# Gated product stored four chunks side by side, one transfer for each convolution stack, halo in two parts

**Profiler page.** The page is one execution under the profiler, slowest core; times in us unless marked ns, Lnnn a source line. Parts: engine busy times, 40 slices in busy tenths (PEclk is TensorE's granted clock), DMA queues, the critical chain, the costliest instruction groups (busy, mean ns, idle before and its releaser), DMA issues.

```text
span 3419.8 us, 48422 instructions; the slowest of 8 cores (3386.5 to 3419.8 us)
## 1 busy us (share of the span) xinstructions
PE 3316.8 (97%) x17631; PEld 1508.6 (44%) x17631; DVE 1188.8 (35%) x1902; ACT 1076.6 (31%) x1796; POOL 534.7 (16%) x471
## 2 busy tenths in 40 slices
PE   7999889999999999999999999999999999899998
PEld 2444335444444443444444444444444444344443
DVE  2113443542332245353142135535233224535322
ACT  3112363342121236253221124535312113625211
POOL 0002040222100204031120012112211010403101
PEclk8899899999999999999999999999999999999999
DMA  9547877576661244223243137222236124522211
GB/s 208 145 98 177 187 170 151 125 193 148 185 197 55 100 129 124 77 72 124 88 161 124 59 117 174 84 76 92 97 115 191 60 88 131 134 74 75 75 60 70
DMA packets 104231, 411.17 MB, mean 120 GB/s; under 512 B 12480, under 2 KB 53696, under 8 KB 72384
## 3 DMA queue, kind: packets, MB, share of 16 engines
q1 hardware_dynamic: 47376, 300.25, 25.1%
q0 software_dynamic: 9504, 63.97, 11.5%
q10 hardware_dynamic: 47120, 43.86, 5.9%
HBM read 386.99 MB, written 85.00 MB: 138 GB/s over the span
## 4 chain that ended last, share of the span: by engine, by line
PE 86%; DVE 4%; issue 3%; ACT 3%; DMA 2%; ACTq 1%; DVEq 0%; POOL 0%; POOLq 0%; SPq 0%
PE ps L86 85%; DVE sb_big L95 2%; ACTq L124 1%; ACT L92 1%; DVE sb_xnT L98 1%; DMA sb_sreg<-a 1%; ACT sb_tmpf L92 1%; DMA a<-sb_big 0%; DMA sb_hT<-x 0%; ACT root L92 0%; PE ps L89 0%; ACT sb_big L92 0%; DVE sb_bst L115 0%; DMA sb_wslots<-w 0%; PE root L86 0%
## 5 line engine op out<-in xcount | busy, mean ns | idle before, releaser
L86 PE MATMUL ps<-sb_xnT,sb_wslots 128*128 128x512 bf16 x8192 | 1840.3, 385 | 45.3 <-DVE sb_tmpf L95 24.7
L86 PEld LDWEIGHTS ps<-sb_xnT,sb_wslots 128*128 128x128 bf16 x8192 | 806.5, 99 | 1029.8 <-issue 149.9
L86 PE MATMUL ps<-sb_big,sb_wslots 128*128 128x512 bf16 (+1 forms) x5520 | 1087.4, 355 | 6.1 <-DVE sb_big L98 3.2
L86 PEld LDWEIGHTS ps<-sb_big,sb_wslots 128*128 128x128 bf16 x5520 | 493.3, 98 | 577.9 <-issue 10.2
L95 POOL TENSOR_TENSOR sb_accq<-sb_accq,sb_sqf 128x512 f32<-128x512 f32 x267 | 339.9, 1273 | 1829.0 <-ACT sb_sqf L92 1816.0
L95 DVE TENSOR_TENSOR sb_big<-ps,sb_tmpf 128x512 bf16<-128x512 f32 x416 | 287.0, 692 | 968.7 <-PE ps L86 887.5
L92 ACT ACTIVATE sb_tmpf<-ps 128x512 f32<-128x512 f32 x352 | 209.3, 597 | 891.7 <-PE ps L86 891.4
L92 ACT ACTIVATE sb_tmpf<-ps,sb_vecs 128x512 f32<-128x512 f32 x256 | 174.7, 688 | 397.7 <-PE ps L86 386.9
L92 ACT ACTIVATE sb_sqf<-sb_hT 128x512 f32<-128x512 f32 x215 | 135.3, 629 | 511.0 <-DVE sb_hT L98 403.2
L86 PE MATMUL ps<-sb_wslots,sb_xnT 128*128 128x512 bf16 x1024 | 229.8, 383 | 13.0 <-DVE sb_big L95 9.6
L98 DVE SCALAR_TENSOR_TENSOR sb_hT<-ps,sb_hT 128x512 f32<-128x512 f32 x128 | 88.4, 691 | 429.3 <-PE ps L86 429.3
(11 more groups left out here) (95 smaller groups left out, 1144.4 us busy)
## 6 DMA issues: line engine op xcount, KB each, us to landing
sb_wslots<-wscratch SPq DMA_DIRECT2D x138, 1024.0 KB, 4.8
sb_wslots<-w POOLq DMA_DIRECT2D x50, 1024.0 KB, 14.7
wscratch<-sb_wslots SPq DMA_DIRECT2D x46, 1024.0 KB, 11.7
sb_sreg<-a ACTq DMA_DIRECT2D x256, 135.0 KB, 5.4
sb_wslots<-wscratch SPq DMA_DIRECT2D x48, 704.0 KB, 4.0
sb_sreg<-x SPq DMA_DIRECT2D x12, 2048.0 KB, 11.5
sb_hT<-x SPq DMA_DIRECT2D x32, 512.0 KB, 7.5
y<-sb_hT SPq DMA_DIRECT2D x32, 512.0 KB, 9.9
```

The source lines that it names most:

```text
L86: return Ins(self.e and self.e.matmul(out, lhsT, rhs, start=start, stop=stop))
```

**Old kernel.**

- time, median of 3 runs: 3401.96 us (3400.08 to 3404.28)
- profiled execution, its own time: 3421.33 us
- span of its slowest core: 3419.8 us
- TensorE (PE) busy: 3316.8 us, 97%
- VectorE (DVE) busy: 1188.8 us, 35%
- ScalarE (ACT) busy: 1076.6 us, 31%
- GpSimd (POOL) busy: 534.7 us, 16%
- stack loads (sb_sreg<-a): 256 transfers of 135.0 KB, 5.4 us to landing
- packets of ScalarE's DMA queue: 47120, 43.86 MB

**Task.**

```python
h = x + 0.5 * swiglu(rms_norm(x), w_gu1, w_down1)
p = rms_norm(h) @ w_in + b_in
a_val, a_gate, b_u, b_v, g_a, g_b = split(p)
a = a_val * sigmoid(a_gate)                    # the gated product
a = causal_depthwise_conv(a, conv_w, width=31) + conv_b
y_a = silu(layer_norm(a)) @ w_a_out
y_b = (gelu(b_u) * spatial_gating(layer_norm(gelu(b_v)))) @ w_b_out
h = h + (sigmoid(g_a) * y_a + sigmoid(g_b) * y_b) @ w_out
h = h + cross_attention(rms_norm(h), rms_norm(mem))
h = h + 0.5 * swiglu(rms_norm(h), w_gu2, w_down2)
y = rms_norm(h)
```

**Change tried.** The gated product is kept, in SBUF and in DRAM, with the four chunks of a half (u) interleaved: for each token four neighbouring bf16 values, one for each of four chunks. Four stores of a chunk become one store of four chunks. The channels are permuted on the host (conv_order), so that block b of 32 partitions, with the four chunks as g, makes one convolution chunk; a stack is then loaded by one transfer with rows of 4320 bytes, where four transfers with rows of 1080 bytes did it, and the matmuls of the convolution read it with a step of four elements. The halo's gated product is masked and stored in two parts. The temporaries of the halo get a ring of four buffers of their own. At the start the load of the second tile of x waits for the seventh sum of squares of the first tile, where it waited for the first weight slot, and the roots and normalisations of ffn1 stand elsewhere in the lists of ScalarE and VectorE. The normalisation of tile 1 for the cross-attention comes after both halves of mp.

```diff
@@ -177,6 +178,11 @@
 
 MADE = ("mp", "vw")
 ONCE = ("k", "vv", "wq", "wo")
+
+
+def shifted(rows):
+
+    return bass.AP(tensor=rows.tensor, offset=rows.offset, ap=[[4, 4]] + [list(a) for a in rows.ap])
 
 
 def weight_plan():
@@ -218,7 +224,8 @@
     w_d = dram_in("w", [len(cast), P, SLOT])
     y_d = nc.dram_tensor("y", [NH, P, DC * TT], F32, kind="ExternalOutput").ap()
     scratch = nc.dram_tensor("wscratch", [len(kept), P, SLOT], BF16, kind="Internal").ap()
-    a_d = nc.dram_tensor("a", [DC, P, HALO + NH * TT], BF16, kind="Internal").ap()
+
+    a_d = nc.dram_tensor("a", [2, P, HALO + NH * TT, 4], BF16, kind="Internal").ap()
 
     def sb(name, shape, dt):
         return es.enter_context(nc.sbuf_tensor("sb_" + name, list(shape), dt))
@@ -241,6 +248,7 @@
     eps = sb("eps", [P, 2], F32)
     warm = sb("warm", [P, 2], F32)
     sqb = sb("sqb", [P, TT], BF16)
+    tmpH = sb("tmpH", [P, NTMPH, HALO], F32)
     tmpf = sb("tmpf", [P, NTMP, TT], F32)
     sqf = sb("sqf", [P, NSQ, TT], F32)
     accq = sb("accq", [P, 2, TT], F32)
@@ -265,10 +273,11 @@
     xn_H = bigb[:, 23040:23296].rearrange("p (c n) -> p c n", n=HALO)
     hid_H = bigb[:, 23296:24000].rearrange("p (j n) -> p j n", n=HALO)
     sq_H = bigb[:, 24000:24256].rearrange("p (c n) -> p c n", n=HALO)
-    a_H = bigb[:, 24256:24512].rearrange("p (c n) -> p c n", n=HALO)
+    a_H = bigb[:, 24256:24512].rearrange("p (u n g) -> p u n g", u=2, g=4)
 
 
     vm = bigb[:, 0:8192].rearrange("p (h c n) -> p h c n", h=2, c=DC)
+    am = bigb[:, 0:8192].rearrange("p (h u n g) -> p h u n g", h=2, u=2, g=4)
     cacc = big[:, 4096:12288].rearrange("p (h c n) -> p h c n", h=2, c=DC)
     caccb = bigb[:, 8192:24576].rearrange("p (h c n) -> p h c n", h=2, c=DC)
     gv = big[:, 4096:12288].rearrange("p (h t n) -> p h t n", h=2, t=4)
@@ -278,7 +287,7 @@
 
 
     sregb = sreg[:, :].bitcast(BF16)
-    stack = sregb[:, 0:NSTACK * 4 * SCOLS].rearrange("p (r g n) -> p r g n", g=4, n=SCOLS)
+    stack = sregb[:, 0:NSTACK * 4 * SCOLS].rearrange("p (r n g) -> p r n g", g=4, n=SCOLS)
     xs = sreg[:, 0:4096].rearrange("p (c n) -> p c n", n=TT)
     memx = sreg[:, 0:2048].rearrange("p (c n) -> p c n", n=NMEM)
     memn = sregb[:, 4096:6144].rearrange("p (c n) -> p c n", n=NMEM)
@@ -291,9 +300,8 @@
     p_sgb = sreg[:, 768:1280]
     p_wsb = sregb[:, 2560:3072].rearrange("p (g s) -> p g s", s=P)
     tmpb = tmpf[:, :, :].bitcast(BF16)
-    tmp_H = big[:, 12256:12288]
-
-    banks, tmps, sqs = Ring(NBANK), Ring(NTMP), Ring(NSQ)
+
+    banks, tmps, sqs, tmpHs = Ring(NBANK), Ring(NTMP), Ring(NSQ), Ring(NTMPH)
     roots = [Ring(1), Ring(1)]
     bank, tmp_at, sq_at = banks.at, tmps.at, sqs.at
 
@@ -332,9 +340,9 @@
     h_in = [[count("h_in%d_%d" % (h, q), 16) for q in range(4)] for h in range(2)]
     y_out = [[count("y_out%d_%d" % (h, q), 16) for q in range(4)] for h in range(2)]
     xs_in = count("xs_in", 16)
-    a_out = [count("a_out%d" % i, 16) for i in range(16)]
+    a_out = [[count("a_out%d_%d" % (h, u), 16) for u in range(2)] for h in range(2)]
     stack_in = [count("stack_in%d" % i, 16) for i in range(NSTACK)]
-    landed = {k: count("landed_" + k, 16) for k in ("vecs", "vb", "prep", "xh", "mem", "ah")}
+    landed = {k: count("landed_" + k, 16) for k in ("vecs", "vb", "prep", "xh", "mem", "ah0", "ah1")}
 
 
     before = {}
@@ -541,11 +549,11 @@
                                  None, late)
                         r = stack_no(n, c)
                         b = banks.open(pe, (n, "mix", "conv", c), act_step, (n, "conv", "sq", c))
-                        pe.wait_ge(stack_in[r % NSTACK], (n, c, 3))
+                        pe.wait_ge(stack_in[r % NSTACK], (n, c))
                         for q in range(8):
                             for g in range(4):
                                 m = pe.matmul(psum[b][32 * g:32 * g + 32, :], wc[:, 4 * cc + g, q, :],
-                                              stack[:, r % NSTACK, g, 4 * q:4 * q + TT], q == 0, q == 7)
+                                              stack[:, r % NSTACK, 4 * q:4 * q + TT, g], q == 0, q == 7)
                         m.then_inc(group, (n, "mix", "conv", c))
                         b = banks.open(pe, (n, "mix", "s", c), dve_step, (n, "mix", "m", c))
                         for tc in range(4):
@@ -745,6 +753,8 @@
                     act_root(0, "ffn1")
             act.wait_ge(landed["xh"], 0)
             act.activation(sq_H, h_H, AF.Square).then_inc(act_step, ("H", "ffn1", "sq", 7))
+            act_root(1, "ffn1")
+            act_root("H", "ffn1")
 
         def act_ffn(p, t):
             what = "ffn" + t
@@ -755,9 +765,7 @@
                         for sub in range(2):
                             j = 2 * jj + sub
                             if n == "H":
-                                if j > 0:
-                                    act.wait_ge(dve_step, ("H", what, "hid", j - 1))
-                                out = tmp_H
+                                out = tmpH[:, tmpHs.open(act, (n, what, j), dve_step, (n, what, "hid", j)), :]
                             else:
                                 out = tmpf[:, tmps.open(act, (n, what, j), dve_step, (n, what, "hid", j)), :]
                             act.wait_ge(group, (n, what, "g", j))
@@ -767,9 +775,6 @@
                                     act_root(2 * p + 1, "ffn2")
                                 elif p > 0:
                                     act_root(2 * p - 1, "fin")
-                            if p == 0 and t == "1" and n == 0 and j == 1:
-                                act_root(1, "ffn1")
-                                act_root("H", "ffn1")
                             if t == "2" and p + 1 < NPAIR and iu in (1, 3):
                                 act_square(2 * p + 2 + (iu == 3), "ffn1", j % 4 + 4 * (n % 2))
                     if t == "2" and p + 1 < NPAIR and n == 2 * p and iu in (2, 4):
@@ -786,45 +791,48 @@
                         act_root(n, nxt)
 
         def act_sig(n, ps_name, label, bias, c, free):
-            out = tmp_H if n == "H" else tmpf[:, tmps.open(act, (n, "mix", label, c), dve_step, (n, "mix", free, c)), :]
-            if n == "H" and c > 0:
-                act.wait_ge(dve_step, ("H", "mix", free, c - 1))
+            if n == "H":
+                out = tmpH[:, tmpHs.open(act, (n, "mix", label, c), dve_step, (n, "mix", free, c)), :]
+            else:
+                out = tmpf[:, tmps.open(act, (n, "mix", label, c), dve_step, (n, "mix", free, c)), :]
             act.wait_ge(group, (n, "mix", ps_name, c))
             act.activation(out, ps_of(n, "mix", ps_name, c), AF.Sigmoid, bias=vcol(bias + c)).then_inc(act_step, (n, "mix", label, c))
 
         def act_glu(p):
+            waiting = None
             for iu in range(2):
                 for n in halves(p, True):
                     for c in range(4 * iu, 4 * iu + 4):
                         act_sig(n, "ag", "asig", V_BIN + 8, c, "a")
-                        if n != "H" and c > 4 * iu:
-                            act_store_a(n, c - 1)
+                        if c == 4 * iu + 1 and waiting is not None:
+                            act_store_a(*waiting)
                         if n == 2 * p and c == 0:
                             act_root(2 * p + 1, "mix")
-                    if n != "H":
-                        act_store_a(n, 4 * iu + 3)
+                    waiting = (n, iu)
                     if n == 0 and iu == 0:
                         act_root("H", "mix")
-            if p == 0:
-                act.wait_ge(dve_step, ("H", "mix", "mask"))
-                act.dma_start(a_d[:, :, 0:HALO].rearrange("c p n -> p c n"), a_H).then_inc(landed["ah"], 0)
-
-        def act_store_a(n, c):
-            r = stack_no(n, c)
-            act.wait_ge(dve_step, (n, "mix", "a", c))
-            act.dma_start(a_d[c, :, HALO + n * TT:HALO + (n + 1) * TT], vm[:, n % 2, c, :]).then_inc(a_out[r % 16], r)
+            act_store_a(*waiting)
+
+        def act_store_a(n, u):
+
+            if n == "H":
+                act.wait_ge(dve_step, ("H", "mix", "mask", u))
+                act.dma_start(a_d[u, :, 0:HALO, :], a_H[:, u]).then_inc(landed["ah%d" % u], 0)
+            else:
+                act.wait_ge(dve_step, (n, "mix", "a", 4 * u + 3))
+                act.dma_start(a_d[u, :, HALO + n * TT:HALO + (n + 1) * TT, :], am[:, n % 2, u]).then_inc(a_out[n % 2][u], (n, u))
 
         def act_stack(r):
 
             n, c = stack_order[r]
-            act.wait_ge(a_out[r % 16], r)
+            u, b = c // 4, c % 4
+            act.wait_ge(a_out[n % 2][u], (n, u))
             if n > 0:
-                act.wait_ge(a_out[stack_no(n - 1, c) % 16], stack_no(n - 1, c))
-            if n == 0:
-                act.wait_ge(landed["ah"], 0)
-            for j in range(4):
-                act.dma_start(stack[32 * j:32 * j + 32, r % NSTACK, :, :],
```

(58 more changed lines are left out.)

**Effect.** Run time went up by 2.6%.

The changed kernel took 3491 us (its undisturbed runs lie between 3489.2 and 3493.7 us) against 3401 us (3401.1, with a fourth run of the kernel before): a ratio of 1.0263, with a 95% interval of 1.0243 to 1.0284. It is slower by about 90 us. Some executions, of the kernel before as well, had one or both dies at a clearly lower granted clock; every comparison here is between executions without that.

The account below looks back on a forecast made before the run. TensorE, busy 97% of the span, was taken to bound the kernel, so only shorter waits help. Terms 9.6 + 2 + 4 + 5 + 4 + 3 + 3 = 30.6 us gave 3371 us, between 3352 and 3402 us.

Parts of the forecast that it names:

- The step that failed in the prediction: Convolution on TensorE: a group's 32 matmuls stay at 1.91 us though the moving operand is read with a step of 8 bytes.
- the rival: Convolution: the 8-byte step slows the 64 groups by half, +61 us, time 3432 us; chance about one in six.
- four streams reading at once: Convolution matmuls: 32 take 1.91 us together, four streams at once; the slower-read risk of +61 us was set there.
- The 9.60 us in the v projection: First pair, TensorE's wait before the second half of the v projection: all 9.60 us go.
- The step from fewer issues to a free ScalarE: First pair: four stack-load issues replace sixteen that took ScalarE 7.94 us with GELUs behind; part of the 9.60 us.
- The 3.88 us behind the v projection: First pair, TensorE's wait following the 9.60 us: about 2 of 3.88 us go.
- The late sum of squares: Convolution stage, ScalarE: the sum of squares, 5.25 us late, comes in time with one issue a stack; 4 us.
- The normalisation behind both halves of the made weights: The x normalisation, moved behind the second half of the made weights, takes off about 5 of 5.8 us.
- The start: Kernel start: x loads sooner, and the root with the 5.5 us wait for xnT no longer stands behind two SiLUs; 4 us.
- The halo's own ring: Halo's gated product: a ring for its temporaries gives about 3 us.
- VectorE had room for these writes: VectorE's writes with the 8-byte step come in a stage where it has room; no size given.
- The three later pairs: The three pairs of tiles after the first, which lack the halo: 1 us each, 3 us in the sum.

**Why the prediction was wrong.**

The change was predicted to bring 3402 down to 3371 us, with one chance in six that it would end slower, at 3432 us. It took 3491 us.

**The main cause is that the convolution's matmuls read their moving operand with a step of 8 bytes, which halves their rate.** Their 64 groups of 32 went from 1.91 to 3.84 us each, 124.0 to 244.4 us of TensorE's time, and TensorE sets the end. With this read alone put into the kernel before, it took 3491 us; with all of the change in place but for this read, and the rows of the stack's transfer put outermost so that it is spread over more DMA engines, it took 3370 us. The step that failed in the prediction is the one that let the strided read go at the old price, with a rival at one in six; and the rival was sized at half a group more, +61 us, where a group doubled. The row of 1.91 us was measured for a contiguous read, and was carried over to a form that no row had.

The prediction tied the risk to four streams reading at once. That is wrong as well: with the same step in the u projection, one stream through the whole array, 8 matmuls went from 1.89 to 3.77 us. With 4 bytes the convolution group took 2.00 us. The Trainium skill, in SBUF — State Buffer, section Door 1: The DMA port swizzle, and in Advanced Engine Details and Errata, section Memory Cachelines, states lines of 16 bytes and full speed with at least two hits on a line. A step of 8 bytes has two hits in 16 bytes, so by that rule the read would be free; the measured half rate decides against it here, and only the direction (a wider step costs, a narrow one doesn't) agrees.

**A second cost was not in the prediction at all: the stack's single transfer has the four shifts outermost, and by its busy share and its packets it uses four of the 16 DMA engines.** With contiguous reads and that transfer the kernel took 3463 us and TensorE waited 83.2 us for stacks, while the mean busy share of the DMA engines was 0.26 in a stretch of nearly only stack loads; with the 32 rows outermost, same bytes and same row size, it took 3370 us, and each transfer had 12 small packets more, as many as 16 engines are more than four. The Trainium skill, in DMA: Bandwidth & Descriptors, section Why a DMA increments its semaphore by 16 and not by 1, says that the number of engines is the largest up to 16 that divides the outermost counts of both access patterns. The counts here are 4 and 128 with the shifts outermost, 32 and 128 with the rows, so 4 and 16 engines. The traces agree: 0.26 x 16 = 4.2 engines, and the 12 packets. In the changed kernel this cost shows as 20 us only (3491 against 3471 us with the order mended), because the doubled matmuls leave the loads more time: TensorE waited 12.0 us for stacks there, and 83.2 us with the fast matmuls. The two costs don't add: on the mended kernel of 3370 us, the step alone costs 101 us, the transfer alone 93 us, and both together 121 us. Undoing only one of them gives back 20 us (the transfer) or 28 us (the step) of 121, and would have acquitted each in turn.

The terms of the sum, one by one:

- The 9.60 us in the v projection were said to go, since four issues replace sixteen and the halo is stored early. The halo's wait did go, but the four issues took 23.99 us, one of them 21.45 us, and the gap stayed at 10.22 us. With the rows outermost the issues took 2.66 us and the gap was gone. The step from fewer issues to a free ScalarE took the price of an issue to be independent of what it issues.
- The 3.88 us behind the v projection, of which 2 were to go, stayed at 3.89 us with the two faults removed. They stand behind VectorE's statistics and ScalarE's root, which the change doesn't touch.
- The late sum of squares, 5.25 us on the profiled core (2.5 us on another), taken at 4 us: the wait is gone in every version of the changed kernel.
- The normalisation behind both halves of the made weights, 5 of 5.8 us: the wait is gone in every version of the changed kernel.
- The start, 4 us: the first 32 matmuls of tile 1 ended between 48.1 and 52.2 us on the eight cores of before, and between 45.8 and 48.1 us with the faults removed (medians 49.7 and 46.5), so about 3 us. The wait for tile 1's normalised input, 5.5 to 6.3 us, did not vanish as a whole: 3.9 to 4.3 us for ScalarE's output and 0.7 to 1.0 us for the input stand there now.
- The halo's own ring, 3 us: nothing found. The waits of the 32-column groups of the feed-forward were 4.9 us before and after. In the gated product one wait of 1.60 us a half took the place of three (0.99, 0.60 and 0.24 us), since VectorE's last full chunk, now written with the step, takes 1.36 us. VectorE had room for these writes, as predicted: TensorE's waits for this kind of instruction rose only from 5.3 to 7.3 us in all.
- The three later pairs, 3 us in all: behind the first pair the listed waits were 31.9 and 34.0 us on two cores of before and 32.1 us on the profiled core with the faults removed. No gain is clear from that.

With both faults removed, the rest of the change measured 31 us of gain, where the sum was 30.6. That the total agrees is in part luck: the listed waits of TensorE fell from 92.4 us (core 3 of before) to 73.3 us (core 5), 19 us. The granted clock was 0.987 to 0.990 before and 0.991 to 0.994 then, which was no term; 0.4% of 3370 us is 13 us, an estimate that would cover the rest. Why the clock was higher was not tested.

**What to carry to other kernels.**

When a layout is changed to please the DMA, price the reader first: look for a row of the busiest engine with the same step in bytes as the new read, and if there is none, give that price its own term and not a small chance. For the bf16 moving operands here, a step of 4 bytes cost 5% and one of 8 bytes doubled the time. Read the outermost count of every transfer's access pattern before counting its rows; and when undoing one part gives back little, undo the other as well before calling it innocent, as two slow things side by side hide each other.

**What the runs showed of the hardware that was not expected.**

- VectorE pays for the step too. Writing the gated product with a step of 8 bytes, the same instruction went from 750 ns (before) to 1359 ns (after):

```profile
L98 DVE SCALAR_TENSOR_TENSOR sb_big<-ps,sb_vecs,sb_tmpf 128x512 bf16<-128x512 f32 x64 | 47.7, 750 | 148.3 <-ACT sb_tmpf L92 142.9 <-PE ps L86 5.4
```

```profile
L99 DVE SCALAR_TENSOR_TENSOR sb_big<-ps,sb_vecs,sb_tmpf 128x512 bf16<-128x512 f32 x64 | 85.3, 1359 | 122.7 <-ACT sb_tmpf L93 118.8 <-PE ps L87 3.9
```

  The Trainium skill, in Vector Engine (DVE) Microarchitecture Reference, section 5.2 Measured stream behaviour on trn2, states that a port streams at its full rate only over pairs of adjacent 4-byte words starting on an 8-byte boundary; its measurements are of VectorE with 4-byte elements. A step of 8 bytes has no such pairs, so this row, with 2-byte elements, agrees with it in direction. TensorE's numbers (4 bytes 5%, 8 bytes twice the time) have the same pattern, but only these two steps were run.

- A DMA issue can hold its engine's queue for 21.45 us. It did so with the transfer confined to four engines, in a stage where weights are loaded and stored as well (mean busy share of the DMA engines 0.98 from 350 to 360 us); with the same bytes in another order the longest of the 64 issues took 1.68 us. What exactly filled up was not tested.
- The profile gives no time to landing for the transfers of the narrow kind (540.0 KB, no figure), and a median of 7.5 us for the same size with the rows outermost.
